# A decoder layer's first mixer in another order: recurrence of the prefix's first half first, own tokens kept on chip, loads throttled

### What is the reference?

```python
def hybrid_mixer(x, ...):
    proj = x @ w_in                                    # D -> [pool | lru | gate], 1024 each
    y_pool = multiscale_pool(u_pool, w_pool, b_pool, pool_scale)     # windows 2/4/8/16, per-group linear map
    h = rg_lru(causal_depthwise_conv(u_lru, conv_w, conv_b), w_a, b_a, w_x, b_x, lam)
    y_lru = h * jax.nn.gelu(u_gate)
    return jnp.concatenate([y_pool, y_lru], axis=-1) @ w_out

def rg_lru(x, ...):                                    # x: [B, S, 1024]
    r = sigmoid(block_diag(x, w_a) + b_a); i = sigmoid(block_diag(x, w_x) + b_x)
    log_a = -8 * r * softplus(-lam); a = exp(log_a); mult = sqrt(1 - exp(2 * log_a)); mult[0] = 1
    return scan over the sequence of h = a * h + mult * i * x

y = hybrid_mixer(x, ...);              x = layer_norm(ALPHA * x + y)
y = memory_cross_attention(x, mem, ...); x = layer_norm(ALPHA * x + y)     # 256 memory tokens, 4 heads
y = square(relu(x @ w1)) @ w2;         x = layer_norm(ALPHA * x + y)
```

### What was edited?

Pass 0 runs the recurrence over all eight channel groups of the prefix's first block (steps 0 to 7), then over its second block (8 to 15), then over the own tokens (16 to 23). X holds the first block from the start and then, from step 8, the second; D holds the own tokens, loaded once, and the GeLU gate's products take them from there. These products move from the front to steps 3 to 7, the kv units to steps 8 to 23, pooling stays in steps 16 to 21. The lru weights' four slots are loaded twice in pass 0, where two of them were loaded once. Loads that came whole come in quarters, each with a semaphore of its own. Up to the first load for the output projection, a load is issued only when the third last before it has landed. The small weights w_a, w_x and w_pool are laid out on the host so that each partition's row is contiguous. The pooling's results of pass 0 go to seven places in X instead of four.

```diff
--- before.py
+++ after.py
@@ -39,11 +39,7 @@
 
 def where(g):
 
-    if g < 16:
-        return (g // 4) % 2, 4 * (g // 8) + g % 4
-    if g < 24:
-        return 2, (g - 12 if g < 20 else g - 20)
-    return 3, g - 24
+    return g // 8, ((g + 4) % 8 if g // 8 == 1 else g % 8)
 
 
 def earlier(g):
@@ -51,7 +47,7 @@
 
 
 def lru_name(g):
-    return ("lru", 0 if g < 8 else 1 if g < 20 else 2 if g < 24 else 3, where(g)[1] // 2)
+    return ("lru", (g + 4) // 8, where(g)[1] // 2)
 
 
 def kvs(lo, hi):
@@ -59,19 +55,16 @@
 
 
 FILL0 = {s: [] for s in range(24)}
-FILL0[0] = [("gate", 6)]
-FILL0[1] = [("gate", 7)]
-for _s, _i in ((3, 0), (4, 1), (5, 2), (6, 3), (7, 5), (8, 6), (9, 8), (10, 9), (11, 11), (12, 12), (13, 14), (14, 15),
-               (15, 17)):
-    FILL0[_s] = kvs(_i, {6: 5, 8: 8, 10: 11, 12: 14, 14: 17}.get(_s, _i + 1))
-FILL0[16] = kvs(18, 20) + [("pool", 0), ("pool", 1)]
-FILL0[17] = kvs(20, 23) + [("pool", 2)]
-FILL0[18] = kvs(23, 26) + [("pool", 3)]
-FILL0[19] = kvs(26, 29) + [("pool", 4), ("map", 0)]
-FILL0[20] = kvs(29, 32) + [("map", 1), ("pool", 5)]
-FILL0[21] = [("pool", 6)]
-FILL0[22] = [("map", 2), ("pool", 7)]
-FILL0[23] = [("map", 3)]
+for _s in range(4):
+    FILL0[3 + _s] = [("gate", _s)]
+FILL0[7] = [("gate", _j) for _j in range(4, 8)]
+for _s, _lo, _hi in [(8 + _i, 2 * _i, 2 * _i + 2) for _i in range(8)] + [(16, 16, 18), (17, 18, 19), (18, 19, 21), (19, 21, 22),
+                     (20, 22, 24), (21, 24, 26), (22, 26, 29), (23, 29, 32)]:
+    FILL0[_s] = kvs(_lo, _hi)
+for _s, _c in ((16, 0), (17, 1), (17, 2), (18, 3), (19, 4), (19, 5), (20, 6), (21, 7)):
+    FILL0[_s].append(("pool", _c))
+for _s, _g in ((20, 0), (21, 1), (22, 2), (22, 3)):
+    FILL0[_s].append(("map", _g))
 FILL1 = {0: [("gate", 2)], 1: [("gate", 3)], 2: [("gate", 4), ("gate", 5)], 3: [("gate", 6), ("gate", 7)],
          4: [("pool", 0), ("pool", 1)], 5: [("pool", 2), ("map", 0), ("pool", 3)],
          6: [("pool", 4), ("map", 1), ("pool", 5)], 7: [("pool", 6), ("map", 2), ("pool", 7), ("map", 3)]}
@@ -79,12 +72,16 @@
 
 def mixer_order(p):
 
-    order = [("gate", j) for j in range(6)] + [("proj", 0)] if p == 0 else [("proj", 24), ("gate", 0), ("gate", 1)]
+
+    order = [("proj", 0)] if p == 0 else [("proj", 24), ("gate", 0), ("gate", 1)]
     for s in range(NSTEP[p]):
-        if s + 1 < NSTEP[p]:
-            order.append(("proj", G0[p] + s + 1))
+        after = [("proj", G0[p] + s + 1)] if s + 1 < NSTEP[p] else []
+        if (p, s) != (0, 7):
+            order += after
         order += (FILL0, FILL1)[p][s]
         order.append(("gates", G0[p] + s))
+        if (p, s) == (0, 7):
+            order += after
     return order
 
 
@@ -175,9 +172,9 @@
     pp_d = dram("pp", [128, NPP])
     lnp = dram("lnp", [6, 128, D])
     wall = dram("wall", [NWB, 128, 4096])
-    w_a = dram("w_a", [8, 128, 128])
-    w_x = dram("w_x", [8, 128, 128])
-    w_pool = dram("w_pool", [4, 256, 256])
+    w_a = dram("w_a", [128, 8 * 128])
+    w_x = dram("w_x", [128, 8 * 128])
+    w_pool = dram("w_pool", [128, 4 * 2 * 256])
     out_d = dram("out_tok", [TOK, D], kind="ExternalOutput")
     m_s = dram("m_s", [4, 128, 4096], BF16, kind="Internal")
     v_s = dram("v_s", [4, 128, 4096], BF16, kind="Internal")
@@ -243,8 +240,8 @@
             b = 6144 + (f % 2) * 2048 + n * 1024
             return AB[:, b:b + 1024]
 
-        def mix_at(p, mb):
-            b = 1024 * mb if p == 0 else 24576 + 1024 * mb
+        def mix_at(p, cc):
+            b = 1024 * (cc % 7) if p == 0 else 24576 + 1024 * (cc % 4)
             return (X if p == 0 else RG)[:, b:b + 1024]
 
         def bank(b):
@@ -281,9 +278,10 @@
         d_turn = [sig(f"d_turn{i}") for i in range(2)]
         d_pt = [sig(f"d_pt{i}") for i in range(2)]
         d_first = [sig(f"d_first{i}") for i in range(4)]
+        d_half = [sig(f"d_half{i}") for i in range(4)]
         d_own = [sig(f"d_own{i}") for i in range(4)]
-        d_x0, d_x1, d_xm, d_pp, d_wg, d_wp, d_mem, d_xh, d_gb = (
-            sig(n) for n in ("d_x0", "d_x1", "d_xm", "d_pp", "d_wg", "d_wp", "d_mem", "d_xh", "d_gb"))
+        d_xm, d_pp, d_wg, d_wp, d_mem, d_xh, d_gb = (
+            sig(n) for n in ("d_xm", "d_pp", "d_wg", "d_wp", "d_mem", "d_xh", "d_gb"))
 
         OU, OXC, OTI, OTA, OA = 5120, 7200, 10272, 12320, 14368
 
@@ -310,14 +308,15 @@
             LAST[name] = _pos
 
         ORDER = []
+        H_ENDS = {}
         for _p in range(NPASS):
             for u in MIXER[_p]:
                 _pos += 1
                 name = (lru_name(u[1]) if u[0] == "proj" else u if u[0] == "kv"
                         else (u[0], _p, u[1] // 2) if u[0] in ("gate", "pool") else None)
-                if u == ("map", 0) and _p == 0:
-                    H_LOW_ENDS = _pos
-                if u == ("pool", 7) and _p == 0:
+                if u[0] == "map" and u[1] in (0, 2) and _p == 0:
+                    H_ENDS[8 + u[1] // 2] = _pos
+                if u == ("proj", 23):
                     D_ENDS = _pos
                 if name is not None:
                     if name not in LAST:
@@ -340,7 +339,7 @@
                 del _in[8], _in[9]
                 _in[4] = _in[5] = "D"
                 LAST["D"] = D_ENDS
-            s = min((s for s in _in if s < 8 or LAST[name] < H_LOW_ENDS), key=lambda s: (LAST.get(_in[s], 0), s))
+            s = min((s for s in _in if s < 8 or LAST[name] < H_ENDS[s]), key=lambda s: (LAST.get(_in[s], 0), s))
             SLOT[name] = s
             BEFORE[name] = _in[s]
             _in[s] = name
@@ -396,7 +395,7 @@
         FOLDS = [i for i in range(32) if i % 4 >= 2]
 
         def xsrc(g):
-            return (Dv, Xv, Dv, Xv)[where(g)[0]]
+            return (Xv, Xv, Dv, Xv)[where(g)[0]]
 
 
         def lagged_order():
@@ -466,20 +465,17 @@
                 name = lru_name(g)
                 s = slot(SLOT[name])
                 ring_wait(name)
-                if g == 0:
-                    e.wait_ge(*d_x0.at("x"))
-                if g == 4:
-                    e.wait_ge(*d_x1.at("x"))
-                if g == 16:
-                    for q in range(4):
-                        e.wait_ge(*d_own[q].at("x"))
                 if g == 24:
                     e.wait_ge(*d_xm.at(1))
                 b = BANKS["lru", g] = next_pair(a_u, g)
                 src = xsrc(g)
                 o = (where(g)[1] % 2) * 128
-                wide(b, lambda k: s[:, k * 256 + o:k * 256 + o + 128], lambda k: src[:, k, :], KC).then_inc(
-                    *m_lru.up(g))
+
+                def half_wait(k):
+                    if k % 4 == 0:
+                        e.wait_ge(*d_half[k // 4].at("x"))
+                wide(b, lambda k: s[:, k * 256 + o:k * 256 + o + 128], lambda k: src[:, k, :], KC,
+                     half_wait if g == 8 else None).then_inc(*m_lru.up(g))
 
             def gates(g):
                 e.wait_ge(*v_conv.at("cast", g))
@@ -524,26 +520,22 @@
                     ins.then_inc(*m_kv.up(i, n))
                 m_kv.val["end", i] = m_kv.val[i, 1]
 
-            def first_gates():
-
-                pairs = [next_pair(a_gelu, 0, j) for j in range(4)]
-                w = [slot(SLOT["gate", 0, j // 2]) for j in range(4)]
-                for j in range(4):
-                    BANKS["gin", 0, j] = pairs[j]
-
-                def part(j, ks):
-                    o = (j % 2) * 128
-                    for k in ks:
-                        for tt in range(2):
-                            ins = e.matmul(bank(pairs[j] + tt), lhsT=w[j][:, k * 256 + o:k * 256 + o + 128],
-                                           rhs=Xv[:, k, tt * 512:(tt + 1) * 512], start=(k == 0), stop=(k == KC - 1))
-                    return ins
+            def first_projections():
+
+                w = slot(SLOT[lru_name(0)])
+                for g in range(2):
+                    BANKS["lru", g] = next_pair(a_u, g)
                 for q in range(4):
                     e.wait_ge(*d_first[q].at("w"))
-                    for j in range(4):
-                        ins = part(j, range(4 * q, 4 * q + 4))
+                    for g in range(2):
+                        for k in range(4 * q, 4 * q + 4):
+                            for tt in range(2):
+                                ins = e.matmul(bank(BANKS["lru", g] + tt),
+                                               lhsT=w[:, k * 256 + g * 128:k * 256 + g * 128 + 128],
+                                               rhs=Xv[:, k, tt * 512:(tt + 1) * 512], start=(k == 0),
+                                               stop=(k == KC - 1))
                         if q == 3:
-                            ins.then_inc(*m_gin.up(0, j))
+                            ins.then_inc(*m_lru.up(g))
 
             def gate_in(p, j):
                 name = ("gate", p, j // 2)
@@ -551,8 +543,13 @@
                 ring_wait(name)
                 b = BANKS["gin", p, j] = next_pair(a_gelu, p, j)
                 o = (j % 2) * 128
```

(76 more changed lines are left out.)

### What did one profiled run look like?

How to read it: one execution, slowest core, us unless ns; L and a number is a source line. 1 busy time by engine, 2 the same in 40 slices (tenths; PEclk the granted TensorE clock), 3 DMA queues, 4 the chain that set the end, 5 groups by cost and what they waited for, 6 DMA issues and landing times.

```text
span 3007.0 us, 34025 instructions; the slowest of 8 cores (2986.4 to 3007.0 us)
## 1 busy us (share of the span) xinstructions
PE 2841.2 (94%) x13504; PEld 1317.3 (44%) x13504; DVE 1074.1 (36%) x1334; ACT 791.4 (26%) x987; POOL 174.1 (6%) x263
## 2 busy tenths in 40 slices
PE   6689898899999999999999997999999999999997
PEld 2256454344444444444444443443444444444443
DVE  0467566677601002002016767578211011011025
ACT  1458556123320120120220354031410210210203
POOL 1000000000000000000000000000000000000005
PEclk9789999899999999999999998999999999999998
DMA  9699997455663433434445734467643434434432
GB/s 156 98 166 173 174 176 149 144 153 138 119 121 60 95 71 73 82 70 84 77 92 140 167 60 117 141 151 140 124 84 69 85 71 83 76 66 86 83 57 112
DMA packets 133275, 329.50 MB, mean 110 GB/s; under 512 B 91520, under 2 KB 92800, under 8 KB 98944
## 3 DMA queue, kind: packets, MB, share of 16 engines
q0 software_dynamic: 37680, 251.74, 45.8%
q1 hardware_dynamic: 95440, 75.59, 8.8%
HBM read 516.11 MB, written 25.17 MB: 180 GB/s over the span
## 4 chain that ended last, share of the span: by engine, by line
PE 84%; DMA 6%; DVE 5%; issue 2%; another core or an unknown queue 1%; ACT 1%; POOL 0%; SPq 0%; POOLq 0%; DVEq 0%; ACTq 0%
PE pd L612 35%; PE pd L691 29%; PE pd L454 12%; DMA RG<-wall 4%; PE pd L668 3%; DVE A L944 2%; PE pd L636 2%; PE pd L503 2%; DMA X<-B 1%; DMA X<-xpk 1%; DVE A L947 1%; PE pd L516 1%; PE pd L521 1%; DVE X L947 0%
## 5 line engine op out<-in xcount | busy, mean ns | idle before, releaser
L612 PE MATMUL pd<-RG,H 128*128 128x512 bf16 x5376 | 1169.3, 380 | 11.8 <-DVE A L944 11.3
L691 PE MATMUL pd<-X,RG 128*128 128x512 bf16 x4096 | 885.5, 379 | 3.7 <-DMA X<-B 2.2
L612 PEld LDWEIGHTS pd<-RG,H 128*128 128x128 bf16 x5376 | 527.0, 98 | 652.1 <-issue 22.7
L691 PEld LDWEIGHTS pd<-X,RG 128*128 128x128 bf16 x4096 | 400.6, 98 | 487.5 <-issue 4.9
L947 DVE TENSOR_TENSOR A<-A,pd 128x512 f32<-128x512 f32 x192 | 131.8, 687 | 1093.9 <-PE pd L612 1093.9
L748 ACT ACTIVATE pd<-pd 128x1024 f32<-128x1024 f32 (+1 forms) x152 | 132.8, 874 | 1241.9 <-PE pd L691 1241.9
L944 DVE SCALAR_TENSOR_TENSOR A<-A,pd 128x512 f32<-128x512 f32 x192 | 130.5, 680 | 404.0 <-PE pd L612 367.7
L1174 POOL DMA_DIRECT2D RG<-wall x198 | 105.0, 534 | 2374.9 <-PE pd L612 1051.7
L454 PE MATMUL pd<-X,RG 128*128 128x512 bf16 x960 | 212.5, 382 | 21.8 <-DMA X<-xpk 21.5
L748 ACT ACTIVATE H<-pd 128x1024 bf16<-128x1024 f32 (+1 forms) x168 | 151.5, 902 | 52.6 <-PE pd L454 37.7
L454 PEld LDWEIGHTS pd<-X,RG 128*128 128x128 bf16 x960 | 94.4, 98 | 137.6 <-issue 26.2
(11 more groups left out here) (93 smaller groups left out, 1293.1 us busy)
## 6 DMA issues: line engine op xcount, KB each, us to landing
RG<-wall POOLq DMA_DIRECT2D x190, 1024.0 KB, 9.4
A<-xtok SPq DMA_DIRECT2D x16, 1024.0 KB, 8.9
RG<-lnp SPq DMA_DIRECT2D x12, 1024.0 KB, 8.9
H<-wall POOLq DMA_DIRECT2D x10, 1024.0 KB, 29.4
X<-xk POOLq DMA_DIRECT2D x8, 1024.0 KB, 18.2
RG<-m_s POOLq DMA_DIRECT2D x8, 1024.0 KB, 11.2
RG<-v_s POOLq DMA_DIRECT2D x8, 1024.0 KB, 7.2
out_tok<-A SPq DMA_DIRECT2D x8, 1024.0 KB, 4.1
```

The source lines that it names most:

```text
L612: ins = e.matmul(bank(b), lhsT=lhs(n), rhs=w[:, k * 512:(k + 1) * 512], start=(n == 0), stop=(n == nk_each * len(blocks) - 1))
L691: ins = e.matmul(bank(b), lhsT=s[:, k * 256 + o:k * 256 + o + 128], rhs=Xv[:, k, half * 512:(half + 1) * 512], start=(k == 0), stop=(k == ...
```

### How long did it take before?

| | us |
|---|---|
| time, median of 3 | 3010.67 (3007.49 to 3011.56) |
| profiled execution, its own time | 3008.55 |
| its span, slowest core (core 3) | 3007.0 |
| spans of the 8 cores | 2986.4 to 3007.0 |
| TensorE busy | 2841.2 (94%) |
| VectorE busy | 1074.1 (36%) |
| ScalarE busy | 791.4 (26%) |
| GpSimd busy | 174.1 (6%) |
| chain that ended last | TensorE 84%, DMA 6%, VectorE 5% |

### What happened to the run time?

The kernel now needs 0.67% less time.

The changed kernel takes 2989.1 us, the median of three runs (2987.30 to 2991.42), against 3010.67 us. The ratio to the kernel before is 0.9933 with a 95% interval of 0.9916 to 0.9949: faster by 0.67%, about 20 us, half of the 38.7 us that was forecast. The profiled execution took 2987.3 us; its slowest core is now core 4.

A forecast was written before the change was run, and what follows sets the result against it. Transfers were taken to bound the mixer's start and the memory matrices' streaming. TensorE's idle sum of 69 us instead of 107, and 3 us less at low clock, gain 41 us; less 3 us for residual loads: 2972 us, range 2955 to 2990.

The forecast's parts named there:

- First stage: Start of the first pass's mixer: first quarter at 14.5 us, then 14 us of gaps, 7 us for weights, 16 us at step 3.
- Twelve products without a gap, to about 172 us: After step 3's wait: twelve 7 us products run without a gap to about 172 us, covering the second half's load.
- About 315 us of TensorE work behind that point: After about 172 us: 16 products with gates, 32 memory units of 3.66 us, pooling and maps remain, about 315 us.
- About 12 us of transfer-bound waits in steps 8 to 15, then 5 us in small ones: Steps 8 to 15: 17 us of transfers each against 15.3 us of TensorE work, 12 us more idle, then 5 us.
- The 13.36 us wait for the pooling at the end would go: Mixer's end: TensorE's 13.36 us wait for VectorE's recurrence and pooling goes, as the last step is full of memory units.
- Output projection at about 505 us: End of the first pass's mixer: output projection starts at about 505 us instead of 545.74, a gain of 41 us.
- the way to a slower kernel: Mixer's end: memory weights, stores, output weights and residual loads pile up, 45 us or more, kernel 3025 us; chance of slower 0.06.
- 3 us for residual loads behind: Taken back from the gain: 3 us for residual loads, which must wait for the late memory units.
- Some 3 us less at the low clock: Up to the output projection: some 3 us less at the low clock, besides the smaller idle sum.

### Why the prediction had the direction right and the size wrong

**Main cause of the measured gain.** TensorE was idle for 108.1 us before the first output projection and is idle for 86.8 us now, with unchanged work. Most of the gain lies in the first stage (68.8 to 46.8 us), 8.0 us more in the stretch of the folding units, and 8.7 us are lost again at the end. In the first stage twelve products keep TensorE busy without a gap from 86 to 175 us, and the last four of them, gate products kept for this place (146.49 to 174.12 us), cover the load of the second half's tokens, which could be issued only from 139.49 us, when their buffer came free. The gain needs the own tokens to stay on chip as well: with one more 4 MB load of them, placed among the folding weights, the kernel took 3008.4 us, as much as before. The limit on loads in flight is no part of it: with the limit taken out the change took 2987.3 us, and the old order with the limit was slower by 0.34%.

**Main cause of the missing half.** TensorE waits 23.17 us for the output projection's weights, which have to come behind the folding weights that were moved to the last steps. With the last four folding weights (4 MB) not loaded, the wait was 6.33 us. With the folding units one or two places earlier in steps 17 to 22 and pooling later, the wait was 7.22 us and the kernel took 2970.1 us, inside the range forecast for the change. So the order of folding units and pooling in the last steps costs 17 to 19 us (2970.1 us against 2987.5 us with the limit lifted at the output weights, taken alongside, and against 2989.1 us).

**Point by point.**

- *First stage:* it was forecast to have its first quarter at 14.5 us, gaps of 14 us between quarters, 7 us for the second weight block and 16 us at step 3. Measured: 15.45, 9.7, 7.8 and 13.87 us. Right, 4.7 us too pessimistic in sum. Of the 7.8 us, 5.61 us were the wait for VectorE's first convolution, which the forecast put on a transfer.
- *Twelve products without a gap, to about 172 us:* right that there is no gap; the second half's first projection began at 174.98 us with no wait. That the time is near is partly luck: the idle time was 4.7 us less than forecast and the busy time 7.7 us more (128.2 us against 120.5).
- *About 315 us of TensorE work behind that point:* 9 us too much. From 174.98 to 521.25 us TensorE was busy for 306.3 us. The two errors in busy time nearly cancel (434.4 us in all, 435.5 forecast).
- *About 12 us of transfer-bound waits in steps 8 to 15, then 5 us in small ones:* 8.6 us there and 8.2 us after (1.89, 0.19 and 6.15 us). Right in sum. The run with the own tokens loaded a second time confirms that this stretch is transfer-bound: its waits between 258 and 327 us grew from 10.5 to 27.0 us.
- *The 13.36 us wait for the pooling at the end would go, as the last step is full of folding units:* right, no such wait is in the timeline. Pooling's results also got seven places instead of four, and which of the two removed the wait was not tried.
- *Output projection at about 505 us:* this step failed. Without the 23.17 us it would have been 498 us; with them it was 521.25. The sum had no term for the output weights. The forecast named their pile-up with the last folding weights, stores and residual loads only as the way to a slower kernel, and priced it at 45 us or nothing. The missing term is the queue's work: seven loads of 1 MB, issued from 463.92 us on, the last of them the fourth output weight. At 6.4 us each they come to 45 us, so to about 509 us even with nothing else, against 498 us at which TensorE was ready: at least 11 us of waiting. The last landed at 520.24 us. In these 56.3 us GpSimd's queue had 88.4% of the DMA engines' time, 49.8 us, for 7.64 MB (the seven loads are 7.34 MB; the next two output weights, issued at 506.36 and 513.48 us, shared the engines at the end), and SyncE's queue, with four stores of 0.5 MB and a residual load, 9.1%, 5.1 us.
- *3 us for residual loads behind:* right in size (3.3 us), wrong in cause, so by luck: the longer waits behind the start were for output weights (6.9 us against 0.4).
- *Some 3 us less at the low clock:* right. The projection's start moved 24.5 us and the idle sum 21.3 us; the other 3.2 us are matmuls that ran faster.

**Why the limit on loads is innocent.** With the limit ended before the output weights, the fourth of them was issued at 481.67 instead of 498.64 us and landed at 518.69 instead of 520.24 us. The DMA engines had a share of 1.01 from 475 to 498 us and of 1.03 from there to 520 us, and a load issued earlier only shares them for longer. The Trainium skill, DMA: Bandwidth & Descriptors, section "Issuing engines are not separate DMA queues", says that transfers of all issuing engines run on the same 16 DMA engines and interleave. The trace agrees: from 475 to 520 us GpSimd's queue took 90.6% of the 16 engines' time and SyncE's queue, with the folded stores and one residual load, 11.0%.

**What the clock adds.** In the long wait the granted clock fell to 0.50, which is 1.2 GHz (0.50 from 510 to 520 us). Ahead of it, behind 6.15 us of idling, 32 matmuls of 128x512 took 9.21 us; at 1.00 they take 7.07 us. The Trainium skill, TensorE: Matmul & The Clock Gate, section "What's actually happening", says that the throttled state is the default and that activity releases it; the fall to 0.50 in the idle stretch and the 1.00 of the busy ones agree. Against the kernel before, the clock is worth 3.2 us in all.

**What stays open.** Holding the residual loads or the stores back until the output weights have landed was not tried. By their 11.0% of the DMA engines' time from 475 to 520 us they are worth 5 us at most, an estimate; the rest is weights. With the four loads left out the last weight still took 21.02 us. The smaller parts of the change (loads in quarters, small weights laid out by row, seven places for pooling) were not taken back one by one, so a share of the gain may be theirs.

### What carries over to other kernels?

When fill work is moved later, its transfers move with it: add up everything that the queue must carry between the last slots coming free and the first use of the next stage, and compare it with the compute left in that stretch, as a term of the sum and not as a tail risk. Where transfers bound a stretch, a byte saved is time saved (here 4 MB were worth 19 us); issuing a load earlier into full DMA engines only reorders the landings. Place the units that need most bytes per microsecond of compute so that the queue never runs dry ahead of a stage boundary.

### What did the runs show that was not expected?

- A limit on loads in flight can cost time even where the transfers bound the stage: where it waited for all three loads of a 1.5 MB quarter before issuing the next, a quarter took 13.9 us instead of about 10, and the DMA share from 30 to 40 us was 0.73 where it had been 1.02.
- A 1 MB load issued 17 us earlier into full DMA engines landed 1.6 us earlier, after 37.0 us on its way instead of 21.6.
- A wait shown as "issue" ahead of the output projection was a wait for a transfer: TensorE waited there for four weight blocks in turn, and only the chain of waits named the last.
